# Two transformer blocks on one core: high and low parts of the MLP activations in one buffer with padded rows

**Profile.** How to read it: one execution, slowest core, us unless ns; L and a number is a source line. 1 busy time by engine, 2 the same in 40 slices (tenths; PEclk the granted TensorE clock), 3 DMA queues, 4 the chain that set the end, 5 groups by cost and what they waited for, 6 DMA issues and landing times.

```text
span 2986.4 us, 50952 instructions
## 1 busy us (share of the span) xinstructions
PE 2891.1 (97%) x22340; PEld 2661.5 (89%) x22340; DVE 1666.4 (56%) x1484; ACT 1280.4 (43%) x1210; POOL 133.6 (4%) x111
## 2 busy tenths in 40 slices
PE   6899999999999999999999999999999999999998
PEld 5899987899889997889999789999978998899887
DVE  7878877785444444454455654444745444444444
ACT  3334444444334443345454444443344443344433
POOL 0011110000000000000022320000000000000000
PEclk8799999999999999999999999999999999999999
DMA  9998878596556665545451015556554555555553
GB/s 360 385 315 295 273 242 284 189 359 216 193 193 190 195 195 176 201 170 180 152 180 48 10 45 185 196 196 217 178 183 142 197 188 193 193 191 194 183 189 122
DMA packets 300453, 596.74 MB, mean 200 GB/s; under 512 B 12144, under 2 KB 17776, under 8 KB 299760
## 3 DMA queue, kind: packets, MB, share of 16 engines
q1 hardware_dynamic: 294864, 587.83, 58.3%
q10 hardware_dynamic: 5408, 6.23, 0.8%
HBM read 583.80 MB, written 6.29 MB: 198 GB/s over the span
## 4 chain that ended last, share of the span: by engine, by line
PE 82%; DVE 9%; DMA 4%; ACT 3%; issue 2%; POOL 0%; SPq 0%; ACTq 0%; DVEq 0%
PE ps L2275 29%; PE ps L2228 26%; PE ps L2791 9%; PE ps L2375 3%; DVE ada_acc L1483 3%; PE ps L2390 3%; DVE wL L1325 2%; DMA ada<-w_ada 2%; PE ps L2912 2%; PE ps L2671 2%; ACT wH L765 2%; PE ps L2351 1%; DMA raw<-w_up 1%; PE ps L2252 1%; ACT sqx L869 1%
## 5 line engine op out<-in xcount | busy, mean ns | idle before, releaser
L1325 DVE TENSOR_TENSOR wL<-raw,wH 128x2048 fp32r<-128x2048 f32 x436 | 1004.3, 2304 | 1118.4 <-ACT wH L765 1114.2
L765 ACT ACTIVATE wH<-raw 128x2048 fp32r<-128x2048 f32 x436 | 837.7, 1921 | 1263.2 <-PE ps L2228 456.5
L2275 PE MATMUL ps<-actH,wH 128*128 128x256 f32 x2816 | 780.3, 277 | 3.6 <-DVE wL L1325 3.6
L2275 PE MATMUL ps<-actH,wL 128*128 128x256 f32 x2816 | 778.1, 276 | 0.0
L2275 PE MATMUL ps<-actL,wH 128*128 128x256 f32 x2816 | 778.1, 276 | 0.0
L2275 PEld LDWEIGHTS ps<-actH,wH 128*128 128x128 f32 x2816 | 529.2, 188 | 6.9 <-DVE wL L1325 4.5
L2275 PEld LDWEIGHTS ps<-actL,wH 128*128 128x128 f32 x2816 | 529.2, 188 | 0.1
L2275 PEld LDWEIGHTS ps<-actH,wL 128*128 128x128 f32 x2816 | 529.1, 188 | 0.0
L2228 PE MATMUL ps<-wH,hidH 128*128 128x512 f32 x1024 | 403.5, 394 | 1.3 <-DVE wL L1325 1.3
L2228 PE MATMUL ps<-wH,hidL 128*128 128x512 f32 x1024 | 400.5, 391 | 0.0
L2228 PE MATMUL ps<-wL,hidH 128*128 128x512 f32 x1024 | 397.5, 388 | 0.0
(11 more groups left out here) (419 smaller groups left out, 3674.8 us busy)
## 6 DMA issues: line engine op xcount, KB each, us to landing
raw<-w_in SPq DMA_DIRECT2D x96, 1024.0 KB, 5.2
ada<-w_ada SPq DMA_DIRECT2D x80, 1024.0 KB, 8.2
raw<-w_up SPq DMA_DIRECT2D x64, 1024.0 KB, 5.3
raw<-w_down SPq DMA_DIRECT2D x64, 1024.0 KB, 5.1
raw<-w_mlp_up SPq DMA_DIRECT2D x64, 1024.0 KB, 5.2
raw<-w_mlp_down SPq DMA_DIRECT2D x64, 1024.0 KB, 5.0
raw<-w_gates SPq DMA_DIRECT2D x48, 1024.0 KB, 5.1
raw<-w_o SPq DMA_DIRECT2D x16, 1024.0 KB, 6.6
```

The source lines that it names most:

```text
L765: nc.scalar.activation(wH[:, s % SPLIT if L[name]["spg"] > 1 else r % SPLIT, :, :], raw[:, slot, :, :], ACT.Copy).then_inc(wh_ready, 1)
L1325: nc.vector.tensor_tensor(wL[:, b, :, :], raw[:, slot, :, :], wH[:, b, :, :].bitcast(F32), ALU.subtract).then_inc(wl_ready, 1)
L2275: ins = nc.tensor.matmul(out, w[:, b, k, cols], v[:, kk, :], start=(kk == 0 and j == 0 and n % 2 == 0), stop=(kk == STEP_K * spg - 1 and j ...
```

**Starting point.**

| | before |
|---|---|
| median of 3 runs | 2988.76 us (2987.86 to 2993.49) |
| profiled execution: time, span | 2988.18 us, 2986.4 us |
| mean granted clock of TensorE, share of full | 0.981 |
| TensorE matmul busy | 2891.1 us, 97% |
| weight load busy | 2661.5 us, 89% |
| VectorE, ScalarE, GpSimd busy | 1666.4, 1280.4, 133.6 us |
| read from HBM | 583.80 MB, 198 GB/s over the span |

**Reference program.**

```python
# first block
h = modulate(rms_norm(x, pre_norm_ffn[l]), shift_f, scale_f)
f = jnp.square(jax.nn.relu(h @ w_up[l])) @ w_down[l]
x = x + gate_f[:, None, :] * rms_norm(f, post_norm_ffn[l])
...
# second block
hdn = jnp.square(jax.nn.relu(_rms_norm(x, norm_mlp_pre[l]) @ w_mlp_up[l]))
x = x + _rms_norm(hdn @ w_mlp_down[l], norm_mlp_post[l])
```

**Change tried.**

`hidH` and `hidL` become slices of one buffer. Row k of it holds the 256 values of the high part, the 256 of the low part and 4 unused ones, so rows are 2064 bytes apart instead of 1024 within each part. The region's start `R0` goes down by 160 bytes, and with it every buffer counted from it; `o`, `sqo` and `hid` end up 32 bytes higher. The instructions that write the two parts address four strips of 256 values.

```diff
+PAIR_PAD = 4
...
-    R0 = ACT0 + 215 * 512
+    R0 = ACT0 + 215 * 512 - 160
...
-    hidH = at("hidH", [P, HT, T], F32R, R0 + HIGH_AT + 128)
-    hidL = at("hidL", [P, HT, T], F32R, R0 + 32 * 1024 + LOW_AT + 128)
-    o = at("o", [P, TT, D], F32, R0 + 64 * 1024 + LOW_AT + 128)
+    pairs = at("hid_pairs", [P, HT, 2 * T + PAIR_PAD], F32R, R0)
+    hidH, hidL = pairs[:, :, 0:T], pairs[:, :, T:2 * T]
+    o = at("o", [P, TT, D], F32, R0 + 64 * 1024 + 4 * HT * PAIR_PAD)
...
-    sqo = at("sqo", [P, TT, GC], F32, R0 + 80 * 1024 + LOW_AT + 128)
+    sqo = at("sqo", [P, TT, GC], F32, R0 + 80 * 1024 + 4 * HT * PAIR_PAD)
...
-    hid = at("hid_sq", [P, GT * T], F32, R0 + 80 * 1024 + LOW_AT + 128)
+    hid = at("hid_sq", [P, GT * T], F32, R0 + 80 * 1024 + 4 * HT * PAIR_PAD)
...
+    def tiled(ap):
+        return ap.rearrange("p (a b) -> p a b", b=T)
...
-                nc.scalar.activation(flat(hidH[:, bass.ds(GT * r + i * (GT * L.unroll(name)), GT), :]), hid[:, :],
+                nc.scalar.activation(hidH[:, bass.ds(GT * r + i * (GT * L.unroll(name)), GT), :], tiled(hid[:, :]),
                                      ACT.Copy).then_inc(hidH_ready, 1)
...
-                nc.vector.tensor_tensor(flat(hidL[:, at_, :]), hid[:, :], flat(hidH[:, at_, :]).bitcast(F32),
+                nc.vector.tensor_tensor(hidL[:, at_, :], tiled(hid[:, :]), hidH[:, at_, :].bitcast(F32),
                                         ALU.subtract).then_inc(hidL_ready, 1)
```

**Forecast.** The prediction took TensorE to bound the down projections, with no matmul removed and the strip writes running beside it. Possible savings of 8 or 6 us and a slowdown to 3004 us left about no change, 2986 us, range 2966 to 3002.

**After the run.** The edit hardly moved the run time (+0.49%).

The kernel with the change takes 3004.78 us (median of 14 runs, 2992.59 to 3017.01), against 2989.39 us for the kernel before (median of 14 runs, 2982.92 to 2996.86). The ratio is 1.0049 with an interval of 1.0038 to 1.006, so the change costs 11 to 18 us, about 14.7 us.

The account below looks back on a forecast made before the run.

Parts of the forecast that it names:

- TensorE bounds the down stages: Four down projections: the chain of waits between 700 and 1000 us holds only TensorE; 3,072 matmuls, about 703 us.
- 2 ns on each of their 3,072 matmuls: Four down projections: a change of 2 ns per matmul would be 6 us, or 0.2% of the whole.
- writes in four strips: ScalarE's copy and VectorE's subtraction: even a tenth more on both, 7 us of engine time, would run beside TensorE's work.
- the place of the loaded tiles matters little: Down projections: matmul medians of 393, 388 and 391 ns, against 392, 392 and 391 at other addresses, show little dependence.
- within 0.2%: Whole kernel: the outcome of a time within 0.2% of before, chance 0.37.
- without changing an operation: Lower upper region: it moves other buffers too but changes no operation; no size was given.
- The two ways to faster: Down projections: matmuls all at the best median, 8 us saved, or matching the up stage, 6 us; faster by over 0.2%, chance 0.35.
- all three matmuls at the best median: Down projections: all three matmuls coming to 388 ns would save 8 us, giving 2980 us.
- the down stage at the up stage's pace by the column: Down projections: 226.8 ns a matmul instead of 228.9 would save 6 us.
- The way to slower: Down projections: starts not multiples of 64 bytes add some 5 ns to each matmul, 3004 us; slower by over 0.2%, chance 0.28.

**Why the prediction failed.**

The change makes the kernel 14.7 us slower (11 to 18), and the main cause is that TensorE's pace in two kinds of stage depends on the addresses of its operands. In the four down stages, the down projections of the two MLPs, 768 matmuls went from 175.79 to 178.30 us, 9.8 us over all four; in the branch stage of the second block, whose streamed operands `yH` and `yL` went down with the region, 192 matmuls went from 21.77 to 22.84 us, 2.6 us on the chain. With the padded pairs alone a down stage took 178.30 us and the piece of the branch stage 21.77; with the lowered region alone it was 175.79 and 22.84. These 12.4 us are the part that was shown. The output projection of the first block, which loads tiles from the lowered region, adds about 0.4 us, and the remaining 2 us lie within the interval of the total.

The prediction forecast 2986 us, about no change, with a range of 2966 to 3002, and was wrong. Step by step:

- That TensorE bounds the down stages and that 2 ns on each of their 3,072 matmuls are 6 us: right. Their loss of 3.2 ns is 9.8 us.
- That ScalarE's and VectorE's writes in four strips would run beside TensorE: right. They took as long as before, 1,062 and 1,218 ns. With one buffer without the 4 unused values, written in strips, a down stage took 176.93 us, and with two buffers at the same offset modulo 256, written in one run each, 176.93 us too.
- That the place of the loaded tiles matters little, so that moving them costs about nothing: this is the step that failed. The move cost 3.2 ns on each matmul, 9.8 us. The step was read from the durations of the matmuls, whose medians (393, 388 and 391 ns) hardly differ, and from a second pair of buffers with nearly the same medians. The ends of matmuls are modelled, and the durations flatten the difference. From start to start the kernel before already showed 232.5, 225.8 and 228.3 ns for its three matmuls: 7 ns between instructions of one shape, which differ in the addresses of what they load and stream and in what runs before them. (They differ in their data too, but the second block repeats these stages on other data to 0.01 us.) Spread over 3,072 matmuls 7 ns would be, as an estimate, 21 us, enough for an outcome well outside "within 0.2%".
- That the lowered region moves other buffers "without changing an operation": true, and wrongly taken as free. No instruction of the branch stage changed; its streamed rows start 160 bytes lower, and each matmul of 256 columns takes 119.0 ns instead of 113.4, 2.6 us on the chain.
- The two ways to faster, all three matmuls at the best median or the down stage at the up stage's pace by the column: neither came. No place that was tried made a down stage shorter than the 175.79 us of the kernel before.
- The way to slower, 3004 us, comes very near the measured time, by luck in good part. It put 15 us on the down stages, which lost 9.8, and had nothing for the branch stage. It held starts that are no multiples of 64 bytes to be the cause, and that is about half of it at most: of the 2.51 us that a stage lost, 1.37 came with the steps of 16 bytes (178.30 us with them, 176.93 in the same single buffer without them). With two buffers at 128 modulo 256, all multiples of 64, the stage took 176.93 us as well; with the two buffers changed over, again all multiples of 64, 177.50 us, against 175.79 before. Steps of 16 bytes are only one way among several to lose the place that the kernel before had.

The Trainium skill, in "TensorE: Matmul & The Clock Gate", section "Step-by-step: what each phase is for", says that TensorE reads the streamed operand and the weights over two independent ports, so that loading the next tile takes no read bandwidth from the running matmul. By that rule moving the loaded tiles should leave the pace alone. The trace differs: with the two buffers of the loaded tiles exchanged, and nothing else, the down stage took 177.50 us instead of 175.79, and its matmuls ran at 224.3 to 235.9 ns instead of 225.7 to 232.6. The measurement decides.

Left open are the rule by which addresses set the pace, and what in the chip makes it so. The runs show that the place of the loaded tile counts (the two buffers changed over), that the place of the streamed rows counts (`yH` and `yL` moved), and that the offset of a tile modulo 256 bytes does not say what its matmul takes: with every tile at 128 modulo 256, the first matmul of a row of the buffers took 229, 229 and 236 ns in a rhythm of three rows that no address has. So what ran before a matmul counts as well. Open too is whether one buffer for both parts costs anything outside the stages, as its totals without the 4 unused values, 2999.6 and 2999.9 us, lie some 3 to 13 us above what its down stages explain.

**What to carry to other kernels.**

Where TensorE runs without waits, treat the addresses of its operands as part of the tuning: a change that moves a buffer can move the pace, here by 1.4% over a down stage and 5% in the branch stage, and a shift of a whole region to make room is not free for the stages that read it. Compare such stages by a piece of the chain divided by its matmuls, or by starts, never by durations whose ends are modelled. Then a difference of 0.5 us in a stage is plain, where totals scatter by several microseconds.

**What the runs showed of the hardware that was not expected.**

- An exchange of the two buffers of loaded tiles took one matmul of 512 columns from 232.6 to 224.3 ns and another from 225.7 to 231.6, all at a granted clock of 1.00 (2.4 GHz), with nothing changed but the two addresses.
- The mean pace of a stage repeats with the addresses: two kernels with different buffers and different writers, but the loaded tiles at the same offset modulo 256, took the same 176.93 us, and the stage repeats in the second block to 0.01 us.
- A single matmul's time does not follow from its own addresses: in these two kernels the first matmul of a row of the buffers takes 229, 229 and 236 ns in turn, though no address repeats every three rows.
- In the down stages no matmul of 512 columns started less than 223 ns after the one before it, in any arrangement. The Trainium skill, in "TensorE: Matmul & The Clock Gate", section "Back-to-back issue gap", gives N / 2.4 + 2.5 ns for an isolated matmul at the full clock, by estimate 215.8 ns for this width; no matmul of these stages reached it.
